# A decoder block's split weights: the low parts of the first gate panels made on GpSimd instead of VectorE

**Profile.** One profiled execution on the slowest core, in us unless ns is written; L12 is line 12 of the kernel. 1 busy time (PEld: TensorE's weight loads), 2 busy tenths in 40 slices (PEclk: granted clock), 3 DMA queues, 4 the chain that ended last, 5 costly groups with the idle time before them and its releaser, 6 DMA issues.

```text
span 2583.8 us, 25098 instructions
## 1 busy us (share of the span) xinstructions
PE 2246.1 (87%) x9986; PEld 1441.3 (56%) x9986; DVE 848.5 (33%) x1453; ACT 570.4 (22%) x825; POOL 300.7 (12%) x520
## 2 busy tenths in 40 slices
PE   7999899999899998989999996987778778777784
PEld 6646667787777877777887773332223222222221
DVE  3356666223655235656343233100000010000002
ACT  4101343323222232334332220110001000000002
POOL 0031000001332004430000000111111111111110
PEclk9999999999999999999999997999999999999998
DMA  4222212232222222124544568999999999999998
GB/s 177 65 73 82 74 66 82 82 98 90 77 79 89 94 95 82 61 83 160 186 163 130 183 223 353 416 412 414 415 414 415 414 414 415 415 413 415 410 412 317
DMA packets 139469, 584.94 MB, mean 226 GB/s; under 512 B 20224, under 2 KB 22400, under 8 KB 85984
## 3 DMA queue, kind: packets, MB, share of 16 engines
q1 hardware_dynamic: 117008, 526.56, 52.2%
q10 hardware_dynamic: 12288, 37.17, 3.8%
q0 software_dynamic: 10064, 19.66, 2.8%
HBM read 560.78 MB, written 39.85 MB: 232 GB/s over the span
## 4 chain that ended last, share of the span: by engine, by line
PE 54%; DMA 31%; DVE 7%; ACT 3%; issue 2%; POOL 1%; SPq 1%; ACTq 0%; DVEq 0%; POOLq 0%
PE bank L614 30%; DMA mem<-w_up 15%; DMA streamed<-w_up 13%; PE bank L635 10%; PE bank L835 6%; PE bank L743 2%; DMA mem<-x_rows,mem 2%; ACT parts L958 1%; DVE parts L1270 1%; SPq L415 1%; PE bank L790 1%; PE bank L794 1%; PE bank L729 1%; DVE mem L1452 1%; DVE mem L1373 0%
## 5 line engine op out<-in xcount | busy, mean ns | idle before, releaser
L614 PE MATMUL bank<-parts 128*128 128x512 f32 x3648 | 869.9, 398 | 19.1 <-ACT mem L1092 6.3
L614 PEld LDWEIGHTS bank<-parts 128*128 128x128 f32 x3648 | 694.4, 192 | 172.9 <-issue 10.1
L835 PE MATMUL bank<-mem 128*64 128x512 f32 (+1 forms) x892 | 415.3, 615 | 102.7 <-DMA mem<-w_up 69.0
L1270 DVE TENSOR_TENSOR parts<-mem,parts 128x1024 fp32r<-128x1024 f32 (+1 forms) x208 | 261.6, 1259 | 667.2 <-ACT parts L958 665.2
L836 PE MATMUL bank<-mem 128*64 128x512 f32 (+1 forms) x884 | 413.3, 617 | 0.0
L958 ACT ACTIVATE parts<-mem 128x1024 fp32r<-128x1024 f32 (+1 forms) x208 | 218.1, 1050 | 796.8 <-PE bank L614 485.3
L835 PE MATMUL bank<-streamed,mem 128*64 128x512 f32 x676 | 319.1, 619 | 81.1 <-DMA streamed<-w_up 60.5
L836 PE MATMUL bank<-streamed,mem 128*64 128x512 f32 x684 | 323.8, 621 | 0.0
L835 PEld LDWEIGHTS bank<-mem 128*64 128x64 f32 x892 | 121.4, 143 | 362.6 <-issue 343.0
L635 PE MATMUL bank<-parts 128*128 128x512 f32 x1152 | 265.4, 392 | 3.1 <-DVE parts L1270 3.1
L835 PEld LDWEIGHTS bank<-streamed,mem 128*64 128x64 f32 x676 | 90.9, 142 | 283.6 <-issue 275.0
(11 more groups left out here) (243 smaller groups left out, 1824.5 us busy)
## 6 DMA issues: line engine op xcount, KB each, us to landing
mem<-w_down SPq DMA_DIRECT2D x75, 1024.0 KB, 29.1
mem<-w_gate SPq DMA_DIRECT2D x70, 1024.0 KB, 28.0
mem<-w_up SPq DMA_DIRECT2D x69, 1024.0 KB, 28.3
mem<-w_in SPq DMA_DIRECT2D x136, 512.0 KB, 3.3
streamed<-w_up SPq DMA_DIRECT2D x59, 1024.0 KB, 28.8
streamed<-w_gate SPq DMA_DIRECT2D x58, 1024.0 KB, 28.5
streamed<-w_down SPq DMA_DIRECT2D x53, 1024.0 KB, 28.9
mem<-w_o SPq DMA_DIRECT2D x32, 512.0 KB, 3.7
```

The lines of the kernel that those rows point to most:

```text
L614: last = nc.tensor.matmul(banks[bank + f][:, :], lhsT=ww[:, kk, f * P:(f + 1) * P], rhs=xx[:, k, :], start=k == 0 and i == 0, stop=k == CK ...
L835: nc.tensor.matmul(bank[0:R, :], lhsT=weights[0], rhs=first, start=k == 0, stop=k == ks - 1)
L1270: V.tensor_tensor(low, at(RING + n % SLOTS * CHUNK, width), high.bitcast(F32), ALU.subtract) \
```

**Starting point.**

| | before |
|---|---|
| median of three runs | 2581.98 us |
| profiled execution, its own time | 2585.64 us |
| span of its trace | 2583.8 us |
| TensorE busy | 2246.1 us (87%) |
| VectorE busy | 848.5 us (33%) |
| ScalarE busy | 570.4 us (22%) |
| GpSimd busy | 300.7 us (12%) |
| mean granted TensorE clock | 0.963 |

**Reference program.**

```python
h = rmsnorm(x, g_norm1)
c_q, k_att, v_att, k_idx, w_idx, hq, hf, hi, hg, ga, gb = split_cols(h @ w_in)   # w_in is 2048 x 8592
y_att = dsa_attention(c_q, k_att, v_att, k_idx, w_idx, g_cq, w_uq, w_qidx, cos, sin)
    # per block of 128 queries: score = sum over 16 index heads of relu(qi @ ki.T) * w,
    # the 128 best keys of each query, softmax attention of 8 heads on them
y_rec = hgrn2(hq, hf, hi, hg, lb, g_hnorm)                                       # gated linear recurrence
merged = sigmoid(ga) * (y_att @ w_pa) + sigmoid(gb) * (y_rec @ w_pb)
x = x + merged @ w_o
x = x + hier_moe(rmsnorm(x, g_norm2), ...)                                       # 32 experts, two per token
out = rmsnorm(x, g_final)
```

**Modification.** GpSimd makes the low parts of the 32 chunks of `ga0` to `ga3`, in one loop that stands behind its 26 RoPE additions in its program. VectorE leaves these chunks out, and waits for the count of low parts ahead of the first chunk that it makes again (of `hq0`). ScalarE's and TensorE's programs are as they were.

```diff
+        POOL_SPLITS = [m for m, n in enumerate(SPLIT) if PANEL["ga0"][0] <= n < PANEL["hq0"][0]]
+
...
                 pool.wait_ge(rope_mul, n + 1)
                 nc.gpsimd.tensor_tensor(o, rope_a[:, n % 2, :], rope_b[:, n % 2, :], ALU.add).then_inc(roped, 1)
 
+
+            pool.wait_ge(low_ready, POOL_SPLITS[0])
+            for m in POOL_SPLITS:
+                high = parts[:, w_high[m % SPLIT_SLOTS]:w_high[m % SPLIT_SLOTS] + CHUNK]
+                low = parts[:, w_low[m % SPLIT_SLOTS]:w_low[m % SPLIT_SLOTS] + CHUNK]
+                pool.wait_ge(high_ready, m + 1)
+                nc.gpsimd.tensor_tensor(low, at(RING + SPLIT[m] % SLOTS * CHUNK, CHUNK), high.bitcast(F32),
+                                        ALU.subtract).then_inc(low_ready, 1)
...
                 for m in range(halves[0], next_splits(done)):
                     n = SPLIT[m]
+                    halves[0] = m + 1
+                    if m in POOL_SPLITS:
+                        continue
+                    if m == POOL_SPLITS[-1] + 1:
+                        dve.wait_ge(low_ready, m)
                     width = CK * (MISC if PANEL["misc"][0] <= n < PANEL["uq0"][0] else 512)
...
                     V.tensor_tensor(low, at(RING + n % SLOTS * CHUNK, width), high.bitcast(F32), ALU.subtract) \
                         .then_inc(low_ready, 1)
-                    halves[0] = m + 1
```

**Effect.** New time over old: 1.0035, so close to no change.

The changed kernel takes 2592.41 us, the median of seven runs (2589.73 to 2595.18); the kernel before, run beside it, takes 2583.98 us. The ratio is 1.0035, with a 95% interval of 1.0025 to 1.0045: slower by about 9 us by the ratio (8.4 us between the medians), where 1 us was forecast, and just above the range given, which ended at 2591 us.

The account below looks back on a forecast made before the run. TensorE was taken to bound the kernel's front, idle during attention steps only where it waits for VectorE's softmax work. 8.0 - 6.8, with about zero for the clock, gave 1 us slower, 2583.5 us, range 2577 to 2591.

Parts of the forecast that it names:

- GpSimd's duration: GpSimd's 1024-wide subtraction takes 2.5 us; with ScalarE's 1.06 us a chunk is ready in some 3.6 us, hidden by two buffers.
- The late first chunk: First gate chunk, behind GpSimd's last RoPE addition, starts only at 222.4 us; index steps start at about 228 instead of 220: 8.0 us lost.
- The relief of VectorE: Attention steps: without subtractions ahead of softmax work, five of TensorE's waits shrink, four times 1.2 and once 1.9, about 6.8 us gained.
- a contention between the two engines: Slow side: VectorE's accesses slow GpSimd and TensorE's chunks wait behind the subtraction, giving 2595 us; chance of slower 0.22.
- TensorE's clock: After the longer gap ahead of the index steps: maybe 1 us more, smaller later waits may return as much; about zero.
- The sum: Whole kernel: 8.0 lost less 6.8 gained, about zero for the clock, so 1 us slower, 2583.5 us, called no change.

**Why the prediction was wrong.**

The main cause: the change makes the kernel slower because GpSimd comes to its first subtraction only behind its RoPE additions, while TensorE's order has that chunk ahead of the index steps. With only the first two subtractions on GpSimd the kernel took 2595.19 us, 0.36% or 9.3 us over the kernel before, as much as with all 32; with the same two alone given back to VectorE it took 2578.52 us, 0.23% under it.

1. GpSimd's duration. A GpSimd subtraction of 1024 elements was put at 2.5 us, from an addition of half the width; it took 2.40 us. Two buffers hid it: TensorE waited for a low part of GpSimd once in the whole kernel, for the first. Right.

2. The late first chunk. It was put at 8.0 us, plus about 1 us for the clock. The chunk started at 222.12, as forecast for 222.4. TensorE's idle time ahead of the chunk and of the first index step grew from 4.5 to 12.3 us, which is 7.8 us. The clock stood at 0.50 behind the gap, and the 24 products took 8.03 us instead of 5.73, another 2.3 us. The step was right in kind and too small by the clock's part, and it left out what the first index step lost at its start: 2.4 us of new waits, while a score accumulation of VectorE was held by a subtraction (2.31 us instead of 0.48).

3. The relief of VectorE: TensorE's waits on VectorE's normalising of the probabilities were to shrink by 6.8 us, as VectorE no longer makes the low parts. This is the step that failed. TensorE's waits on the normalising fell only from 17.4 to 14.7 us, and those on ScalarE ahead of the same products rose by 1.1. VectorE did lose its subtractions, but its normalising of the probabilities, a fast instruction at 0.52 ns per element from SBUF to SBUF, waited for GpSimd's subtraction to end in 12 of the 13 meetings of the two. The meetings are no accident: ScalarE releases GpSimd's next subtraction when TensorE has finished a chunk, and that is when TensorE goes on to the attention step that VectorE's normalising serves. Four such holds ahead of TensorE (1.48 to 2.46 us instead of 0.29 to 0.42) took 6.5 us, nearly all that was counted. The count itself was sound: in the changed kernel with the normalising in a form that is not held (it also sums its row, into a column that nobody reads), all waits ahead of the same products were 10.8 us, against 17.9 in the kernel before, 7.1 us less. The prediction named a contention between the two engines, but only as VectorE slowing GpSimd, with TensorE's chunks waiting behind the subtraction; it went the other way.
   The Trainium skill states this in "SBUF — State Buffer", section "SBUF: two separate sides": the port pair that the two engines share is an exclusive lock for the whole instruction, taken by GpSimd or by a VectorE operation in a two-port mode or with two SBUF inputs (the latter only against a GpSimd operation that reads SBUF), and the later one blocks. The trace agrees: a normalising of 256 elements ended 0.15 us after the subtraction that it met (368.98 and 368.83), a score accumulation with two SBUF inputs took 2.31 us instead of 0.48, and a masking of 384 elements with one input in PSUM that began 0.23 us into a subtraction kept its 0.56 us. One meeting is less clear: a normalising recorded at 292.81 was held for a subtraction recorded 0.04 us later, at 292.85.

4. TensorE's clock was summed as zero. It is not: in the changed kernel the clock was 0.65 over the 4 us behind a wait of 3.15 us and 0.68 over those in which a wait of 2.91 us ended, though behind one of 2.68 us it stayed at 1.00. In the two kernels with the normalising in the form that is not held, where all of these waits were 1.0 to 1.6 us, it was 1.00 in every stretch from 240 us to 520 us. With the normalising in a form that is not held, the changed kernel's time from the first index step to the last products of the attention fell from 275.3 to 265.9 us, 9.4 us; its waits ahead of the transposes of the probabilities fell by 5.5 us of that (16.3 to 10.8), and the clock explains most of the rest (0.96 before it, 1.00 with it, in both 40 us stretches from 280 to 360). But 1.1 us of the 9.4 lies in the first index step, ahead of any normalising, where the clock from 230 to 240 us was 0.83 in the changed kernel and 1.00 in the other: that is not the edit's.

5. The sum. 8.0 - 6.8 is 1.2 us, which on 2581.98 us gives 2583.2; the 2583.5 written down is 0.3 us off, which changes nothing.

The attention goes on to 497 us in the kernel before, not only to 455 us. The account in the traces up to its last products with the values: 7.8 us of idle time, 2.3 us of slow clock, 2.4 us of waits in the index steps at their start, where the score accumulation was held, less 3.3 us that came back later (1.6 on the waits ahead of the transposes, the rest in the clock and in the index steps themselves), makes 9.2 us (505.26 against 496.06, the kernel before first):

```profile
496.06 1.13 PE L729 MATMUL bank<-mem 128*128 128x128 f32 x8 [1.82 <-ACT mem L1028]
```

```profile
505.26 1.13 PE L739 MATMUL bank<-mem 128*128 128x128 f32 x8 [1.82 <-ACT mem L1038]
```

That is in line with the measured difference of 0.35%. Against the 1.2 us of the forecast's sum, 3.5 us are gain that did not come (3.3 instead of 6.8), 2.4 us the held score accumulation, and 2.3 us the slow clock behind the gap. The spans of the two profiled executions differ by 4.0 us only, mainly since the recurrence, whose instructions are the same, took 498.7 us before and 495.1 after, from the first to the last of TensorE's products in one line of it (min, median and max in ns, then first and last start in us):

```profile
L790 PE MATMUL bank<-mem x256: 271/275/423, 650.1 to 1148.8; 128*128 128x128 f32 x128
```

```profile
L800 PE MATMUL bank<-mem x256: 271/275/579, 658.2 to 1153.3; 128*128 128x128 f32 x128
```

The four other kernels, profiled once each, gave 495.1, 495.2, 498.5 and 498.6 us for it. The difference is the clock: in the three traces with the longer stage it was at the 1.2 GHz level for 27 us of it in all (0.97 over the stage), in the three others for 20 us (0.98), and about 7 us more at half the clock make the 3.5 us. It need not belong to the edit, as the kernel before does not always take the same time either: 4 of the 23 runs beside these four kernels took 2578.9 to 2581.2 us, with a mean clock of 0.966, and the other 19 took 2584.8 to 2588.4 us, with 0.959 to 0.965. What chooses is not known. So the 0.23% of the kernel with only the first two low parts given back are not the relief alone: of the 7 us between its profiled span and that of the kernel before, 2.3 us lie ahead of the first gate chunk and 3.5 us in the recurrence.

With both costs removed, the first two low parts on VectorE and the normalising in the form that is not held, the kernel took 2570.50 us, 0.51% under the kernel before. The traces show 11.1 us of this by the end of the attention (484.99 against 496.06); the recurrence adds 3.6 us of the kind above. So handing 30 of the 32 low parts to GpSimd, with a normalising that is not held, is worth 11 to 13 us here, and the change as made lost that and 9 us more.

**To carry to other kernels.**

When work moves to another engine, look at where in that engine's program it comes to stand, not only how long it takes: the first item counted most here, since nothing hid it. Before giving GpSimd work that reads SBUF, list VectorE's instructions on the critical path that are in the fast mode or have two SBUF inputs, and count up to a whole GpSimd instruction for each meeting; a form that is slower alone but is not held can be the faster one. And a wait that drops TensorE's clock costs more than its length, so making such waits shorter can be worth more than their sum.

**What was not expected of the hardware.**

- VectorE's normalising of 256 elements took 0.35 us alone and up to 2.08 us beside a GpSimd subtraction of 2.40 us, which itself kept its length (2341 to 2416 ns over 32 of them). The Trainium skill states such a lock in "SBUF — State Buffer", section "SBUF: two separate sides"; the length of a hold here is what was left of the subtraction. Held normalisings ended 0.08, 0.15, 0.21 and 0.28 us after it for 128, 256, 384 and 512 elements, which at 0.52 ns per element is the whole of their work: they begin it only when the subtraction is over.
- The normalising that also sums its row runs at 1.04 ns per element (480 ns for 256, 347 for 128) instead of 0.52, and was never held (346 to 747 ns over 32). The Trainium skill, in "VectorE: DVE Perf Modes", section "Mode 2×_2P — use both read ports for one tensor", describes the fast mode as one tensor read through both ports; that the summing form leaves it is read from these durations.
- TensorE's clock was at 0.50 behind 12.3 us of idle time and stayed there for the first 4 us of work. Behind the wait of 4.11 us in the kernel before it was 0.57 over 4 us.
